# Residual added by VectorE, output product of the last token tile by column halves, norm gain folded into the router matrix

## What was changed

- x is no longer put into the banks by identity products before the output product. VectorE adds each half of a bank to x in place; the rows then hold the unscaled sum, and TensorE puts them into the banks at expert 16.
- The output product of tile 1 runs by column halves, with the squares, transposes and router products of a half beside those of the next.
- The gain of the norm is multiplied into the router matrix by VectorE, and, for the experts, into the transposed tokens, where a copy by ScalarE was.
- The small loads for the router move behind the load of `w_out`; three loads for expert 1 move ahead.

```diff
 sp.wait_ge(y_pe, ST)
-sp.dma_start(gffn, norm_ffn_g.to_broadcast([128, D])).then_inc(ffn_in, 16)
-sp.dma_start(wrt, w_router[0].rearrange("(p k) n -> p k n", p=128)).then_inc(ffn_in, 16)
-sp.dma_start(brow, b_router.to_broadcast([128, E])).then_inc(ffn_in, 16)
+load(1, 7, 1)
+load(1, 8, 1)
...
 sp.wait_ge(biasb_ready, 1)
 sp.dma_start(wout, w_out[0].rearrange("(k p) n -> p k n", p=128)).then_inc(wout_in, 16)
+sp.dma_start(wrt, w_router[0].rearrange("(k p) n -> p k n", p=128)).then_inc(ffn_in, 16)
+sp.dma_start(brow, b_router.to_broadcast([128, E])).then_inc(ffn_in, 16)
+sp.dma_start(gain[:, :], norm_ffn_g[0].rearrange("(p k) -> p k", p=128)).then_inc(ffn_in, 16)
...
+sp.wait_ge(mixed, 4)
+load(1, 6, 1)
...
 # VectorE
 v.tensor_copy(biasb[0:32, :], bias32[0:32, :]).then_inc(biasb_ready, 1)
+dve.wait_ge(ffn_in, 48)
+v.tensor_tensor(wrt, wrt, gain_k.unsqueeze(2).to_broadcast([128, KD, E]), ALU.mult).then_inc(wrt_ready, 1)
 dve.wait_ge(win_act, 12)
 for j in range(4):
     dve.wait_ge(ssm_pe, j + 1)
     v.tensor_tensor(gateS..., ALU.mult).then_inc(ssm_gated, 1)
...
+def add_rows(t, h):
+    r = rows[:, t, h * 512:h * 512 + 512]
+    v.tensor_tensor(r, bank[2 * t + h][:, :], r, ALU.add).then_inc(h_ready, 1)
...
+def by_gain_T():
+    both = gain[:, :].rearrange("p (h m) -> p m h", h=2).unsqueeze(3).to_broadcast([128, 4, 2, CAP])
+    return v.tensor_tensor(heT..., bank[7]..., both, ALU.mult)
 # ScalarE
-def h_T_copy():
-    return s.activation(heT, grid(bank[7][:, :], 4, 128), ACT.Copy)
...
 # TensorE
-                if j == 1:
-                    pe.wait_ge(ssm_gated, 4)
-                    for n in range(4):
-                        mm(bank[n][:, :], ident[:, :], x_sb[:, n // 2, n % 2 * 512:n % 2 * 512 + 512], start=True, stop=False)
...
 pe.wait_ge(wout_in, 16)
-pe.wait_ge(ffn_in, 48)
+pe.wait_ge(wrt_ready, 1)
+pe.wait_ge(ssm_gated, 4)
+for k in range(KD):
+    for h in range(2):
+        last = out_product(0, k, h)
+last.then_inc(x1_pe, 1)
+for h in range(2):
+    for k in range(KD):
+        last = out_product(1, k, h)
+        if h == 1 and k % 2:
+            last.then_inc(wout_used, 1)
+        if (h, k) == (0, 3):
+            h2_transposes(0, 0, ...); h2_transposes(0, 1, ...)
+        if (h, k) == (0, 6):
+            logits(0, range(KD))
+        if (h, k) == (0, 7):
+            last.then_inc(x1_pe, 1)
+        if (h, k) == (1, 5):
+            h2_transposes(1, 0, ...)
+logits(1, range(4))
 stay_warm(WARM[0])
-h2_transposes(1)
+h2_transposes(1, 1, ...)
 stay_warm(WARM[1])
-logits(1)
+logits(1, range(4, KD))
...
 pe.wait_ge(down_in, 32)
 for n in range(4):
+    residual(n)
     down_bias(n)
...
-WARM = 8, 2, 6, 3
+WARM = 1, 4, 6, 3
```

More of the change, by code:

```diff
@@ L59 @@
 MIDDLE = 4, 4, 4
-END = {E - 5: (4, 2, 2, 4), E - 4: (4, 2, 2, 4), E - 3: (4, 2, 1, 1, 4),
+END = {E - 4: (4, 2, 2, 4), E - 3: (4, 2, 1, 1, 4),
        E - 2: (4, 2, 1, 1, 1, 1, 1, 1), E - 1: (2, 2, 2, 1, 1, 1, 1, 1, 1)}
-WARM = 8, 2, 6, 3
+WARM = 1, 4, 6, 3
 LEVELS = 8
-BLOCK_STEPS = 15
+BLOCK_STEPS = 16
 AGAIN_STEPS = 6
@@ L120, in build @@
         NX = len(xs)
[L122 to L132, removed]
         rows = sb("rows", [128, TT, D])
@@ L150, in build @@
         spT_2 = grid(area[:, 2048:2304], TT, 128)
+        h2T = grid(area[:, 0:1024], KD, 128)
+        lg = grid(area[:, 1024:1088], TT, E)
+        sel = grid(area[:, 1088:1344], TT * TOPK, E)
+        mask = grid(area[:, 1344:1408], TT, E)
+        v8 = grid(area[:, 1408:1424], TT, 8)
+        idx8 = grid(area[:, 1424:1440], TT, 8).bitcast(U32)
+        idxf = grid(area[:, 1440:1456], TT, 8)
+        pe4 = grid(area[:, 1456:1464], TT, TOPK)
+        squares_1 = area[:, 1536:2048], area[:, 2560:3072]
+        wrt = grid(area[:, 2048:2304], KD, E)
+        brow = area[:, 2304:2336]
+        tri = area[:, 3072:3200]
+        gain = sb("gain", [128, KD])
         ident = sb("ident", [128, 128])
@@ L169, in build @@
         par = late[:, 0:54]
-        taps = grid(late[:, 54:54 + KC * W], KC, W)
-        mag = late[:, 240:248]
-        par_rows = ring[0:54, 12 * CH:12 * CH + 128]
+        gain_k = late[:, 54:62]
+        taps = grid(late[:, 62:62 + KC * W], KC, W)
+        mag = late[:, 248:256]
+        par_rows = ring[0:62, 12 * CH:12 * CH + 128]
         tap_rows = at(22, DC)[0:W, :]
@@ L177, in build @@
         pw = grid(at(12, LEVELS * 2 * ST, 768), LEVELS, 2, ST)
-        brow = at(19, E, 1984)
         sm = sb("sm", [128, 12])
@@ L274, in build @@
         wout_used = sem("wout_used")
+        wrt_ready = sem("wrt_ready")
         x1_sq = sem("x1_sq")
@@ L352, in _ @@
                 r0 += ST
+            sp.dma_start(par_rows[r0:r0 + KD, :], norm_ffn_g[0].rearrange("(k p) -> k p", p=128)).then_inc(par_in, 16)
             def load_win(c):
@@ L424, in _ @@
             load(1, 5, 1)
[L425 to L430, removed]
             sp.wait_ge(nums_ready, 1)
@@ L476, in _ @@
             more_blocks()
-            with sp.Fori(MID // 2, E // 2 - 4) as i:
+            with sp.Fori(MID // 2, E // 2 - 3) as i:
                 for half in range(2):
                     refill(i * 2 + half, half, MIDDLE)
-            refill(E - 8, 0, MIDDLE)
-            refill_end(E - 5, 0, PER)
             refill_end(E - 4, 0, PER)
@@ L511, in _ @@
             g.memset(ones, 1.0).then_inc(ones_ready, 1)
-            pool.wait_ge(par_in, 16 * 9)
+            pool.wait_ge(par_in, 16 * 10)
             g.tensor_copy(par_rows[0:ST, :].rearrange("t (g p) -> t g p", g=2),
@@ L600, in _ @@
             g.memset(gate[:, :, E:E + 1], 0.0).then_inc(consts, 1)
-            pool.wait_ge(y_pe, ST)
+            pool.wait_ge(scaled, KC)
             link(g.memset(tri, 1.0))
@@ L633, in _ @@
             act.wait_ge(params_pe, 2)
-            s.activation(taps[:, :, :], bank[7][:, 64:64 + KC * W].rearrange("p (k w) -> p k w", w=W), ACT.Copy)\
+            s.activation(late[:, 54:62 + KC * W], bank[7][:, 54:62 + KC * W], ACT.Copy)\
                 .then_inc(params_sb, 1)
@@ L695, in _, with square, root_and_exp @@
                     .then_inc(silu_ready, 1)
[L697 to L708, removed]
+            def square(t, h):
+                act.wait_ge(h_ready, 2 * t + h + 1)
+                s.activation(squares_1[h], rows[:, t, 512 * h:512 * h + 512], ACT.Square,
+                             accum_out=ss4[:, 2 * t + h:2 * t + h + 1]).then_inc(x1_sq, 1)
+            def root_and_exp(t):
                 act.wait_ge(var_h, t + 1)
@@ L713, in _ @@
                              accum_out=top_sum[:, t:t + 1]).then_inc(probs, 1)
+            square(0, 0)
+            square(0, 1)
+            act.wait_ge(h2T_pe, 1)
+            s.activation(h2T[:, 0:4, :], grid(bank[4][:, :], 4, 128), ACT.Copy).then_inc(h2T_act, 1)
+            root_and_exp(0)
+            s.activation(area[:, 1464:1466], ident[:, 0:2], ACT.Sqrt)
+            square(1, 0)
+            act.wait_ge(h2T_pe, 3)
+            act.wait_ge(logits_pe, 1)
+            s.activation(h2T[:, 0:4, :], grid(bank[6][:, :], 4, 128), ACT.Copy).then_inc(h2T_act, 1)
+            square(1, 1)
+            act.wait_ge(h2T_pe, 4)
+            s.activation(h2T[:, 4:6, :], grid(bank[7][:, 0:256], 2, 128), ACT.Copy).then_inc(h2T_act, 1)
+            root_and_exp(1)
             def h_row_copy():
-                return s.activation(hrow, bank[6][:, :], ACT.Copy)
-            def h_T_copy():
-                return s.activation(heT, grid(bank[7][:, :], 4, 128), ACT.Copy)
+                return s.activation(grid(hrow, 4, 128), bank[6][:, :].rearrange("a (p m) -> a m p", m=4), ACT.Copy)
             def a_T_copy(dst=actT):
@@ L737, in _ @@
             s.activation(gmT, bank[4][96:128, 0:T], ACT.Copy).then_inc(gmT_sb, 1)
-            act.wait_ge(hT_pe, 1)
-            h_T_copy().then_inc(h_T, 1)
             act.wait_ge(nums_ready, 1)
@@ L753, in copy_next @@
                 a_T_copy(act_dst).then_inc(a_T, 1)
-                act.wait_ge(hT_pe, e + 2)
-                h_T_copy().then_inc(h_T, 1)
                 act.wait_ge(spT_pe, e + 1)
+                if spread_dst is spT_2:
+                    act.wait_ge(hT_pe, e + 2)
                 spread_copy(spread_dst).then_inc(spT_sb, 1)
@@ L772, in more_blocks @@
                                 h_row_copy().then_inc(step, 1)
-                                act.wait_ge(step, o + 5)
-                                h_T_copy()
+                                act.wait_ge(step, o + 6)
                                 spread_copy().then_inc(step, 1)
-                                act.wait_ge(step, o + 8)
+                                act.wait_ge(step, o + 9)
                                 sigmoid().then_inc(step, 1)
-                                act.wait_ge(step, o + 12)
+                                act.wait_ge(step, o + 13)
                                 a_T_copy().then_inc(step, 1)
-                                act.wait_ge(step, o + 14)
+                                act.wait_ge(step, o + 15)
```

(145 more changed lines are left out.)

## The program it belongs to

```python
x = x + hybrid_mixer(rms_norm(x, norm_mix_g), ...)      # m @ w_out at its end
h = rms_norm(x, norm_ffn_g)
logits = h @ w_router + b_router                        # 32 experts
top_v, top_e = lax.top_k(logits, 4); gate = softmax(top_v)
x = x + sum over the 4 experts of gate * expert(h)      # expert: 12 MB of float32 weights
out = rms_norm(x, norm_final_g)
```

## The kernel as it stood

| what | value |
|---|---|
| median of 3 runs | 1112.43 us (1111.92 to 1113.12) |
| profiled execution, and its span | 1112.21 us, 1110.5 us |
| PE busy, DVE busy, ACT busy | 1060.8, 284.6, 165.6 us |
| read from HBM | 430.58 MB |
| DMA in 300 to 400 us | 431 GB/s |
| last of the convolution products begins, ends (chain) | 155.76, 166.12 us |
| logits of tile 1 end (chain) | 202.22 us |
| granted clock in 205 to 207, 207 to 209, 209 to 211 us | 0.93, 0.50, 0.72 |
| gather for expert 0 in the chain, x8 | 206.56 us, 3.60 us long |
| first product of expert 0 in the chain | 212.91 us |
| last weight load lands (chain), span ends | 1092.61, 1110.5 us |

### One profiled run, no edit

The page is one execution under the profiler, slowest core; times in us unless marked ns, Lnnn a source line. Parts: engine busy times, 40 slices in busy tenths (PEclk is TensorE's granted clock), DMA queues, the critical chain, the costliest instruction groups (busy, mean ns, idle before and its releaser), DMA issues.

```text
span 1110.5 us, 12064 instructions
## 1 busy us (share of the span) xinstructions
PE 1060.8 (96%) x4951; PEld 457.2 (41%) x4952; DVE 284.6 (26%) x661; ACT 165.6 (15%) x296; POOL 75.3 (7%) x153
## 2 busy tenths in 40 slices
PE   7999999999999999999999999999999999999996
PEld 6888784533333333333333333333333333333332
DVE  6999751311111111111111111111101111111112
ACT  3011301211111111111111111101001111111103
POOL 3975000000000000000000000000000000000000
PEclk9999999999999999999999999999999999999999
DMA  7853488799999999999999999999999999999995
GB/s 226 281 158 146 185 347 358 285 427 426 431 436 427 432 431 431 434 433 433 428 432 432 429 432 431 432 432 430 433 432 431 433 431 431 429 431 428 422 423 235
DMA packets 43035, 432.07 MB, mean 389 GB/s; under 512 B 5647, under 2 KB 21437, under 8 KB 24604
## 3 DMA queue, kind: packets, MB, share of 16 engines
q1 hardware_dynamic: 43004, 431.64, 92.9%
HBM read 430.58 MB, written 1.05 MB: 389 GB/s over the span
## 4 chain that ended last, share of the span: by engine, by line
PE 60%; DMA 26%; DVE 10%; ACT 1%; issue 1%; another core or an unknown queue 1%; SPq 1%; DVEq 0%
PE bank L1483 30%; DMA ring<-w_gate_up 22%; PE bank L1495 13%; DVE bank L936 6%; PE bank L1504 4%; PE bank L1445 4%; DMA ring<-w_down 3%; PE bank L1410 2%; PE bank L1375 2%; ACT area L722 1%; PE bank L1451 1%; PE bank L1476 1%; DVE bank L971 1%; DMA ring<-ssm_b_im 1%
## 5 line engine op out<-in xcount | busy, mean ns | idle before, releaser
L1483 PE MATMUL bank<-ring,area 128*64 128x512 f32 x2048 | 455.9, 602 | 22.3 <-DMA ring<-w_gate_up 22.3
L1483 PEld LDWEIGHTS bank<-ring,area 128*64 128x64 f32 x2048 | 149.4, 139 | 311.8 <-issue 272.5
L1495 PE MATMUL bank<-ring,area 128*64 128x512 f32 x1024 | 227.4, 595 | 6.1 <-ACT area L722 2.6
L1102 DVE TENSOR_SCALAR area<-bank 128x512 f32<-128x512 f32 x32 | 22.1, 692 | 732.6 <-PE bank L1483 732.6
L1495 PEld LDWEIGHTS bank<-ring,area 128*64 128x64 f32 x1024 | 72.0, 137 | 141.2 <-issue 131.7
L1264 PE MATMUL bank<-area,ring 128*128 128x256 f32 x480 | 106.6, 381 | 2.2 <-DMA ring<-w_in 2.2
L1264 PEld LDWEIGHTS bank<-area,ring 128*128 128x128 f32 x480 | 90.3, 190 | 17.1 <-DMA ring<-w_in 2.7
L728 ACT ACTIVATE area<-area 128x512 f32<-128x512 f32 x32 | 20.2, 632 | 486.9 <-DVE area L1102 486.9
L936 DVE SCALAR_TENSOR_TENSOR bank<-ring,spread,bank 128x256 f32<-128x256 f32 x174 | 71.5, 483 | 0.6
L1445 PE MATMUL bank<-rows,pick 128*64 128x512 f32 x256 | 63.6, 618 | 0.4 <-DVE onehot L1091 0.4
L1504 PE MATMUL bank<-area,spT 64*128 64x512 f32 x248 | 61.6, 615 | 0.7 <-ACT area L725 0.7
(11 more groups left out here) (243 smaller groups left out, 492.3 us busy)
## 6 DMA issues: line engine op xcount, KB each, us to landing
ring<-w_gate_up SPq DMA_DIRECT2D x47, 4096.0 KB, 48.9
ring<-w_down SPq DMA_DIRECT2D x26, 4096.0 KB, 46.6
ring<-w_gate_up SPq DMA_DIRECT2D x19, 2048.0 KB, 18.3
ring<-w_gate_up SPq DMA_DIRECT2D x30, 1024.0 KB, 12.0
ring<-w_down SPq DMA_DIRECT2D x18, 1024.0 KB, 21.2
ring<-w_in SPq DMA_DIRECT2D x15, 1024.0 KB, 8.0
ring<-w_down SPq DMA_DIRECT2D x3, 2048.0 KB, 10.8
ring<-w_out SPq DMA_DIRECT2D x1, 4096.0 KB, 14.2
```

Source lines behind the costliest of these rows:

```text
L1102: return v.tensor_scalar(gc, bank[4][:, :], 7.0, None, ALU.min)
L1483: last = mm(bank[4 + b][64 * h:64 * h + 64, :], heT[:, k % 4, k // 4 * 64:k // 4 * 64 + 64], fours(w, b, h), start=False, stop=(k == KD - 1))
L1495: last = mm(bank[b][64 * h:64 * h + 64, :], src[:, k % 4, k // 4 * 64:k // 4 * 64 + 64], w[:, k % 2, h * 512:h * 512 + 512], start=(k == 0 ...
```

## A guess before measuring

Expert loads run without pause once expert 0 frees its first slot, so that moment sets the end. Start 4 us later, 1.5 back: 2.5 slower; about 2 for lower clock: some 4.5, 1117 us, range 1112.5 to 1121.

## Timing with the edit

The edit hardly moved the run time (+0.16%).

The changed kernel takes 1114.49 us (median; 1112.07 to 1116.15) against 1112.52 us before (1110.35 to 1114.06) in the same rounds: the ratio is 1.0016, 95% interval 1.0009 to 1.0023, so it is slower by about 2 us. The profiled execution took 1112.84 us with a span of 1110.8 us, which is at the fast end of its runs. About 0.25 us of the slowdown lies outside the profiled span: the time less the span is 1.9 to 2.05 us in every run with the change and 1.7 to 1.8 us in every run of the kernel before; no run here shows why.

A forecast was written before the change was run, and what follows sets the result against it.

The forecast's parts named there:

- Main cause: Ahead of gating: VectorE, gating at 148.1 us before, first waits for router matrix, bias and gain queued behind w_out.
- when the small loads land: Behind w_out, landing at 162.4 us: router matrix, bias and gain land at 164 to 167 us, output product starts near 170.
- Scaling, gating and the first mix: VectorE's work between the small loads' landing and the output product: 0.4 us (an estimate), 2.5 and 1.4.
- The identity products, 3.4 us: TensorE, ahead of the output product: taking the identity products out of its way saves 3.4 us in the chain.
- The stage behind the output product: Split last-tile product and preloaded Sqrt table bring tile-1 logits about 2 us closer; with the gain product, 1.5 us back.
- the half that was forecast: Gain product on VectorE, in place of ScalarE's copy: returns about half a microsecond.
- The half clock: TensorE after an idle stretch of 7 us: granted clock falls, as to 0.50 before, costing about 2 us more.
- The rival's gain at the gather: Faster side, chance 0.11 faster: a gather at full clock gives about 1.5 us more.
- the way to a faster kernel: Small loads land early enough to hide gating behind convolution products: 3.4, 1.5 and about 1.5 gained, 1106 us; 0.11 faster.
- One for one to the end: Ahead of expert 0's first freed slot: what the change does there reaches the end nearly one for one.

## Afterwards

### Why the prediction had the side right and the size wrong

The prediction was 4.5 us slower, 1117 us; the measured slowdown is 2.0 us, less than half of that. The time lay in its range of 1112.5 to 1121 us. A change of 0.16% counts as "within 0.2%", to which the prediction gave 0.15, and not as "slower", to which it gave 0.74.

- **Main cause, forecast and shown.** VectorE now waits for the router matrix, bias and gain, loaded behind w_out, before it may gate and mix. In the changed kernel it stood idle for 15.42 us, TensorE for 5.31 us, and the first 40 instructions of the output product ran partly at half the granted clock. With only that wait, and the scaling of the router matrix that follows it, moved behind the mixing the kernel took 1106.37 us instead of 1114.62, and 0.9952 of the time before (0.9936 to 0.9968). The change as it stands loses because of where VectorE waits.
- **The step that failed: when the small loads land.** The prediction put them at 164 to 167 us, in order behind w_out, and so the output product at 170 us, 4 us late and after 7 us of idle time. The router matrix and the bias landed at 161.7 and 161.9 us, even before w_out at 162.4; the gain landed at 163.45, the output product started at 167.89, and TensorE had stood idle for 5.31 us. From the issue of w_out that is 1.9 us later than before (19.8 against 17.9), not 4. Scaling, gating and the first mix took 4.44 us from the gain's landing, as forecast (4.3), so the whole miss in this term is the landing. In the Trainium skill, "DMA: Bandwidth & Descriptors", section "Queues, rings and completion order", completion is "not FIFO per issuing engine". The trace agrees: two loads issued 0.4 and 1.05 us after w_out landed about 0.7 and 0.5 us ahead of it.
- **Where the forecast of the landing came from.** The prediction compared with two small b_down loads of the kernel before, which took 17.5 us, and read them as queued behind w_out. Two expert loads of 1 MB each stood between: they were issued from 148.62 us, b_down from 149.72, and b_down landed between 166 and 169 us. At the 431 GB/s that the loads reach later in the kernel, 2 MB take about 5 us, an estimate, which is about as much as b_down landed behind w_out. In the changed kernel the small loads had only w_out ahead of them.
- **What held the last small load.** It was issued only at 157.74 us: the 16 KB load before it had occupied the queue for 8.56 us, behind the router matrix, whose new layout moves 32 floats at a time. In the kernel before no load issued behind w_out in this stretch held the queue for more than 1.29 us, so w_out alone does not do it. Whether the router's layout does was not tested, nor how early the gain would land ahead of the bias. The Trainium skill, "Perfetto Trace Analysis", section "DMA Instruction — HWDGE (DVE, Sync)", says that the reported span of such an issue covers the wait for the descriptor generator, the generation of the descriptors and a semaphore update, and not the movement of the data. The trace agrees as far as it goes: the span is 8.56 us for 16 KB that landed 12.8 us after its issue began.
- **The identity products, 3.4 us, right.** They took 3.43 us in the chain of the kernel before. Put back into the kernel with the wait moved, they start expert 0 3.42 us later in the trace, and the time rises from 1106.37 to 1111.17 us, by 3.8 us when each is taken by its ratio to the kernel before.
- **The stage behind the output product, forecast 1.5 us shorter, is 2.1 shorter.** From the start of the output product to the end of the last logits the kernel before takes 36.09 us in a trace at full clock; rearranged, with the identity products put back and the wait moved, it takes 33.84 us. How much of that is the column halves and how much the gain taken off the rows or the Sqrt table loaded ahead was not tested. From there to expert 0 the two take 9.05 and 9.15 us: the gain product on VectorE takes 0.70 us in the chain where ScalarE's copy took 0.61, so it returns 0.1 us, not the half that was forecast.
- **The half clock, forecast at about 2 us, is 1.8 to 2.9.** The first 40 instructions of the output product took 20.13 and 19.01 us in two traces of the changed kernel and 17.19 us without the gap. With TensorE kept busy by repeated work in the gap, and VectorE waiting nearly as long (14.97 us), the granted clock stayed at 1.00 there and the kernel took 1112.59 us instead of 1114.62, though the gather for expert 0 ran at half clock in that trace. In the Trainium skill, "TensorE: Matmul & The Clock Gate", section "What's actually happening", an idle array is gated down to 1.2 GHz and returns to 2.4 GHz under work. The trace agrees: 0.50 after 5.31 us of idle time, 1.00 again by 175 us.
- **The rival's gain at the gather was not the change's to give.** The prediction counted 1.5 us for a gather at full clock on the faster side. The kernel before has that itself in some executions: 1.96 us in a second trace, 3.60 in the first. With the wait moved the kernel did come to the 1106 us that the prediction named as the way to a faster kernel, but from 3.4 and 2.1 us, without a gain at the gather.
- **One for one to the end, right in the large.** In all eight traces, of both kernels and the edits, the time less the start of expert 0 is 899.0 to 901.3 us, while that start moves from 206.1 to 215.4 us. This scatter of 2.3 us is as large as the effect, so one trace of each kernel could not have shown the slowdown; the medians do.

The sum, from traces with the gather at full clock: 3.4 and 2.1 gained, 5.3 of idle time and 1.8 to 2.9 of half clock lost, so 1.6 to 2.7 us slower; the medians say 2.0, of which about 0.25 lie outside the profiled span. How often either kernel has its gather at half clock, which starts expert 0 about 1.6 us later, was not measured. Nor is it shown that this reaches the end: the second trace of the kernel before had the gather at full clock, started expert 0 0.54 us later than the first, and took 2.5 us longer.

### What to carry to other kernels

A wait in one engine's program order holds back everything behind it: put the wait for an operand just ahead of its first use, not where the operand happens to be prepared. Here work worth 5.6 us was saved ahead of the expert stream, and one early wait for 148 KB of small loads cost 7 to 8. Where an engine idles, price the stretch after the gap as well as the gap, and compare traces from a common event, since two profiles of the same kernel differed here by more than the effect: 2.7 us in time for the changed kernel, 2.5 for the kernel before.

### What the runs showed of the hardware

- The same gather, in the same kernel, ran at clock 1.00 (1.96 us) or at about 0.50 (3.60 us) from one execution to the next; in the changed kernel it took 1.96 us in two traces, and 3.48 us with TensorE's gap filled by repeated products. What decides it was not found.
- Executions of one kernel differ by up to 2.65 us already when w_out is issued (148.09 and 150.74 us for the changed kernel, 148.20 and 150.39 before), and the two executions end as far apart: 2.70 and 2.52 us in time. In the later one of each pair the first 32 projection products, from about 10 us on, had taken 10.07 or 10.23 us instead of 7.17; what slows them was not found.
- A load of 16 KB behind 128 KB in pieces of 128 bytes held the issuing queue for 8.5 to 8.8 us in every trace with the change, while w_out still took 14.1 to 14.4 us to land, as before. The same 16 KB load, issued before w_out and behind a router load in pieces of 1 KB, held the queue for 0.43 us in the kernel before.
